# Layer norm sums over channels: added on GpSimd in float32, then two bfloat16 halves through the ones matmul

## What was changed

The six convolution tiles are added on GpSimd in float32 as they come, five adds for each block. The last add is made twice, once rounded to bfloat16 (half 0) and once in float32, and half 1 is their difference, in bfloat16. TensorE then needs two matmuls of ones for each block of the mean. For the variance the same is done with the squares of blocks 0 and 1; block 2 keeps its six. The casts on VectorE are gone, and what they stood around, the convolution of the sample tokens (`sample`), stands alone. Since the halves and the sum lie where the squares go, ScalarE's squares wait for the last half of the mean. The adds stand in GpSimd's order between the weight loads.

```diff
+                if what == "mean":
+                    p.wait_ge(*g_sum.at(l, "mean half", 1, b))
+                    chain(out[:, 0:n], range(2), lambda k: ones_t[:], lambda k: mean_half(k, lo, hi), True, key)
+                elif b < 2:
+                    p.wait_ge(*g_sum.at(l, "var half", 1, b))
+                    chain(out[:, 0:n], range(2), lambda k: ones_t[:], lambda k: var_half(k, b, n), True, key)
+                else:
+                    p.wait_ge(*a_ln.at(l, "sq", 2, b))
+                    chain(out[:, 0:n], range(6), lambda k: ones_t[:], lambda k: sil_v[:, k, lo:hi], True, key)
...
             def centred(l, b):
                 lo, hi = cb(l, b)
+                a.wait_ge(*g_sum.at(l, "mean half", 1, 2))
...
-            def conv(l, j):
-                for b in range(3):
-                    lo, hi = cb(l, b)
-                    if b == 2:
-                        sample(l, j)
-                    v.wait_ge(*a_conv.at(l, j, b))
-                    e.tensor_copy(out=sil_v[:, j, lo:hi], in_=conv_v(l)[:, j, lo:hi]).then_inc(*v_conv.up(l, "cast", j, b))
...
                     if conv_at(l, j, b) is not None:
-                        conv(l, conv_at(l, j, b))
+                        sample(l, conv_at(l, j, b))
...
-                conv(l, 5)
+                sample(l, 5)
...
+                l, n = divmod(i, len(TILES) // L)
+                if n in (12, 14, 16, 18, 21):
+                    mean_sums(l, {12: 1, 14: 2, 16: 3, 18: 4, 21: 5}[n])
+                if n == 21:
+                    for b in range(2):
+                        var_sums(l, b)
...
+            def mean_sums(l, j):
+                for b in range(3):
+                    lo, hi = cb(l, b)
+                    acc, new = mean_acc(lo, hi), conv_v(l)[:, j, lo:hi]
+                    if j == 1:
+                        g.wait_ge(*a_conv.at(l, 0, b))
+                    else:
+                        g.wait_ge(*g_sum.at(l, "mean", j - 1, b))
+                    g.wait_ge(*a_conv.at(l, j, b))
+                    if b == 2:
+                        g.wait_ge(*v_conv.at(l, "sample", j))
+                    if j == 5:
+                        e.tensor_tensor(out=mean_half(0, lo, hi), in0=acc, in1=new, op=ALU.add).then_inc(*g_sum.up(l, "mean half", 0, b))
+                        g.wait_ge(*g_sum.at(l, "mean half", 0, b))
+                    e.tensor_tensor(out=acc, in0=acc if j > 1 else conv_v(l)[:, 0, lo:hi], in1=new, op=ALU.add).then_inc(*g_sum.up(l, "mean", j, b))
+                    if j == 5:
+                        g.wait_ge(*g_sum.at(l, "mean", j, b))
+                        e.tensor_tensor(out=mean_half(1, lo, hi), in0=acc, in1=mean_half(0, lo, hi), op=ALU.subtract).then_inc(*g_sum.up(l, "mean half", 1, b))
+
+            def var_sums(l, b):
...
+                for i, j in enumerate(JO):
+                    g.wait_ge(*a_ln.at(l, "sq", j, b))
...
+                    if i == 5:
+                        e.tensor_tensor(out=var_half(0, b, n), in0=acc, in1=new, op=ALU.add).then_inc(*g_sum.up(l, "var half", 0, b))
+                        g.wait_ge(*g_sum.at(l, "var half", 0, b))
+                    e.tensor_tensor(out=acc, in0=old, in1=new, op=ALU.add).then_inc(*g_sum.up(l, "var", i, b))
+                g.wait_ge(*g_sum.at(l, "var", 5, b))
+                e.tensor_tensor(out=var_half(1, b, n), in0=acc, in1=var_half(0, b, n), op=ALU.subtract).then_inc(*g_sum.up(l, "var half", 1, b))
```

More of the change, by code:

```diff
@@ L298, in build_program @@
         lnr_v = lambda lo, hi: Uf(LNR_O + lo, hi - lo)
+        mean_acc = lambda lo, hi: Uf(3 * (W // 2) + lo, hi - lo)
+        mean_half = lambda i, lo, hi: sil_v[:, 1 + i, lo:hi]
+        var_acc = lambda b, n: Uf(LNR_O + CUTS[b], n)
+        var_half = lambda i, b, n: Ub((LNR_O + W + 16, LNR_O + CUTS[2])[b] + i * (WB // 2), n)
         sct_h = Uf(TB_O, WB + 2)
@@ L530, in channels @@
                 out = bank(key)
-                p.wait_ge(*(v_conv.at(l, "cast", 5, b) if what == "mean" else a_ln.at(l, "sq", 2, b)))
-                chain(out[:, 0:hi - lo], range(6), lambda k: ones_t[:], lambda k: sil_v[:, k, lo:hi], True, key)
+                n = hi - lo
+                if what == "mean":
[7 more added lines that the diff above has]
+                    chain(out[:, 0:n], range(6), lambda k: ones_t[:], lambda k: sil_v[:, k, lo:hi], True, key)
             def variances(l, b):
@@ L1329, in load @@
                 e.dma_start(out=wb_t[:, i % NWB, 0:nt * nk * 128].rearrange("p (t c) -> p t c", t=nt), in_=src).then_inc(*s_w[i % NWB].up(i, by=16))
+            def mean_sums(l, j):
[17 more added lines that the diff above has]
+            def var_sums(l, b):
+                lo, hi = cb(l, b)
+                n = hi - lo
+                acc = var_acc(b, n)
+                for i, j in enumerate(JO):
+                    g.wait_ge(*a_ln.at(l, "sq", j, b))
+                    if i == 0:
+                        continue
+                    if i > 1:
+                        g.wait_ge(*g_sum.at(l, "var", i - 1, b))
+                    new, old = sil_v[:, j, lo:hi], acc if i > 1 else sil_v[:, JO[0], lo:hi]
+                    if i == 5:
[4 more added lines that the diff above has]
+                e.tensor_tensor(out=var_half(1, b, n), in0=acc, in1=var_half(0, b, n), op=ALU.subtract).then_inc(*g_sum.up(l, "var half", 1, b))
             def loads(n):
```

## The program it belongs to

```python
g = glu_a * jax.nn.sigmoid(glu_b)
cb, new_conf = causal_dwconv(st_conf, g, conf_dw)      # 31 taps
cb = layernorm(cb + conf_dw_b, conf_ln_g, conf_ln_b)
y_b = jax.nn.silu(cb) @ conf_pw + conf_pw_b

def layernorm(x, g, b):
    mu = jnp.mean(x, axis=-1, keepdims=True)
    var = jnp.mean(jnp.square(x - mu), axis=-1, keepdims=True)
    return (x - mu) * lax.rsqrt(var + EPS) * g + b
```

## Where the time went without the edit

| what | value |
|---|---|
| median of 3 runs | 3059.73 us (3058.34 to 3060.42) |
| the profiled execution: its own time | 3058.99 us |
| the profiled execution: span of the slowest core | 3057.3 us (cores 3048.9 to 3057.3) |
| granted TensorE clock, by core | 0.995 to 0.996 |
| TensorE busy | 2998.3 us, 98% |
| VectorE, ScalarE, GpSimd busy | 58%, 28%, 15% |
| share of the chain that ended last | TensorE 93%, VectorE 2%, DMA 2%, ScalarE 1%, issue 1% |

### One profiled run, no edit

How to read it: one execution, slowest core, us unless ns; L and a number is a source line. 1 busy time by engine, 2 the same in 40 slices (tenths; PEclk the granted TensorE clock), 3 DMA queues, 4 the chain that set the end, 5 groups by cost and what they waited for, 6 DMA issues and landing times.

```text
span 3057.3 us, 57419 instructions; the slowest of 8 cores (3048.9 to 3057.3 us)
## 1 busy us (share of the span) xinstructions
PE 2998.3 (98%) x20787; PEld 1947.8 (64%) x20787; DVE 1758.4 (58%) x3755; ACT 864.2 (28%) x1692; POOL 463.7 (15%) x681
## 2 busy tenths in 40 slices
PE   7899999999999999999999999999999999999997
PEld 4566666666666666666666666666666666666664
DVE  3465437656565656656544753565656565665656
ACT  4132123212121213306541412231212131331465
POOL 0000141100000000006320002301010000001531
PEclk9999999999999999999999999999999999999998
DMA  8635635544444444444356357346454544344443
GB/s 196 138 74 89 104 50 100 96 76 75 76 76 76 76 76 72 77 78 67 59 104 129 61 90 114 66 84 99 73 82 73 85 80 79 70 79 78 70 70 126
DMA packets 122565, 263.20 MB, mean 86 GB/s; under 512 B 36272, under 2 KB 64432, under 8 KB 122288
## 3 DMA queue, kind: packets, MB, share of 16 engines
q0 software_dynamic: 74112, 213.48, 41.9%
q1 hardware_dynamic: 43152, 39.06, 4.9%
q10 hardware_dynamic: 5024, 6.98, 0.9%
HBM read 449.11 MB, written 15.97 MB: 152 GB/s over the span
## 4 chain that ended last, share of the span: by engine, by line
PE 93%; DVE 2%; DMA 2%; ACT 1%; issue 1%; SPq 0%; ACTq 0%; DVEq 0%; POOL 0%; POOLq 0%
PE ps L399 85%; PE ps L586 6%; PE ps L500 1%; DMA h<-xT 1%; DMA wb<-w_up 1%; DVE h L1224 0%; DVE xa L1130 0%; DMA wb<-w_in 0%; DVE xb L1130 0%; SPq L1420 0%; DMA xb<-U 0%; ACT L712 0%; ACTq L730 0%; ACT U L707 0%; DVE U L955 0%
## 5 line engine op out<-in xcount | busy, mean ns | idle before, releaser
L399 PE MATMUL ps<-xa,wb 128*128 128x364 bf16 (+6 forms) x8736 | 1335.4, 315 | 22.1 <-DMA wb<-w_in 14.7
L399 PE MATMUL ps<-xb,wb 128*128 128x364 bf16 (+6 forms) x8736 | 1311.0, 312 | 2.4 <-DMA wb<-w_up 2.3
L399 PEld LDWEIGHTS ps<-xa,wb 128*128 128x128 bf16 x8736 | 851.7, 98 | 493.9 <-issue 30.6
L399 PEld LDWEIGHTS ps<-xb,wb 128*128 128x128 bf16 x8736 | 851.7, 98 | 451.0 <-issue 6.1
L1171 DVE SCALAR_TENSOR_TENSOR U<-ps,cstt,U 128x348 f32<-128x348 f32 (+3 forms) x1056 | 610.1, 578 | 226.0 <-ACT U L831 138.8
L831 ACT ACTIVATE U<-ps,cstt 128x364 f32<-128x364 f32 (+2 forms) x528 | 292.0, 553 | 1250.7 <-PE ps L399 1250.6
L1123 DVE TENSOR_TENSOR h<-ps,h 128x364 f32<-128x364 f32 (+4 forms) x672 | 349.4, 523 | 418.8 <-PE ps L399 273.2
L1329 POOL DMA_DIRECT2D wb<-w_up x176 | 93.6, 532 | 1041.2 <-PE ps L399 1041.2
L1361 POOL TENSOR_TENSOR U<-U 128x364 f32<-128x364 f32 (+4 forms) x231 | 198.9, 862 | 273.1 <-ACT U L813 250.9
L813 ACT ACTIVATE U<-h 128x364 bf16<-128x364 f32 (+4 forms) x270 | 133.8, 496 | 263.8 <-DVE h L1123 209.8
L1164 DVE COPY ps<-ps 128x2 f32<-128x2 f32 x296 | 49.9, 168 | 225.1 <-ACT U L831 224.9
(11 more groups left out here) (122 smaller groups left out, 1343.3 us busy)
## 6 DMA issues: line engine op xcount, KB each, us to landing
wb<-w_up POOLq DMA_DIRECT2D x176, 512.0 KB, 5.2
wb<-w_in POOLq DMA_DIRECT2D x68, 512.0 KB, 6.5
wb<-w_down POOLq DMA_DIRECT2D x64, 448.0 KB, 5.3
wb<-w_out POOLq DMA_DIRECT2D x32, 512.0 KB, 5.9
wb<-w_down POOLq DMA_DIRECT2D x32, 512.0 KB, 5.5
wb<-ple_gate POOLq DMA_DIRECT2D x32, 512.0 KB, 5.3
h<-xT SPq DMA_DIRECT2D x8, 728.0 KB, 12.5
yT<-h SPq DMA_DIRECT2D x8, 728.0 KB, 3.3
```

The lines of the kernel that those rows point to most:

```text
L399: ins = e.matmul(out, lhsT=lhs(k), rhs=rhs(k), start=first and k == ks[0], stop=key is not None and k == ks[-1])
```

## Timing with the edit

The edit hardly moved the run time (-0.2%).

The changed kernel takes 3054.12 us against 3060.09 us for the kernel before, medians of 16 runs each: 6.0 us less. The ratio is 0.998, 95% interval 0.9972 to 0.9988, so it is faster by 0.2%, somewhere between 0.12% and 0.28%. (In some runs of every kernel a die of the chip is disturbed and shows a lower clock; medians count these runs, ratios leave them out, and a time called undisturbed is the median without them: 3053.66 against 3059.26 us here, 5.6 us less.)

A forecast was written before the change was run, and what follows sets the result against it. TensorE, busy 98% of the span, was taken to bound the kernel where the change acts. Removed matmuls 5.8 us plus the casts' wait 1.3 us made 7.1 us, giving 3052.6 us, range 3050.8 to 3056.5.

The forecast's parts named there:

- 40 matmuls at 0.146 us, 5.8 us: Mean and variance chains of both layer norms: TensorE loses 40 matmuls of ones, 0.146 us each, 5.8 us in all.
- The casts, 1.3 us, one wait only: Layer 0, second tile of diagonals: without VectorE's casts TensorE's 1.28 us wait goes; no other convolution wait hangs on casts.
- The results of GpSimd are there in time: Layer norms: 72 GpSimd adds, 62 us; the last variance sums end at 1720 to 1723, wanted about 1723 to 1725 us.
- The prediction's case for a slower kernel: Both layers: GpSimd and VectorE adds slow each other, four waits of 4 us, about 3069 us; slower by over 0.2%: 0.09.

## Looking back

### Why the prediction was right, and where it was not

The forecast was 3052.6 us, faster, and 3054.12 us was measured: faster by 6.0 us where 7.1 us had been forecast. That is 0.18% to 0.2%, on the line between "faster by over 0.2%", which had been given 0.62, and "within 0.2%", which had 0.29. The main cause is the one named: TensorE sets the end of the kernel and loses 40 matmuls of ones, which were worth 5.8 us. But two of the other steps were wrong, one by 1.7 us too little and one by 2.4 us too much. That the total came so near is in part luck.

**40 matmuls at 0.146 us, 5.8 us: right.** Two kernels without waits at this place, which differ in layer 1 by 20 such matmuls, differ there by 2.91 us, 0.146 us each.

**The casts, 1.3 us, one wait only: the mechanism was right, the size too small.** The step said that without VectorE's casts the wait for the second tile of diagonals (the stationary operand of a convolution chain) goes, and that no other convolution shows a wait that hangs on a cast. In layer 1 the trace of the kernel before has two more, 0.29 us ahead of the second chain and 1.45 us ahead of the fifth. The way is longer there: the casts hold up `mix`, VectorE's multiply that makes the convolution's input; `mix` releases eight transfers that ScalarE issues; ScalarE takes the next sigmoid only when it has issued them, and the diagonals wait for that. Ahead of the fifth chain TensorE waited 0.88 to 1.72 us on all cores before, and on none after. With the casts alone taken out of the kernel before, the time fell to 3057.0 us and the stretches, from the first convolution chain to the end of the norm, by 2.96 us in the two layers. Ahead of the fifth chain it took a slow issue besides (5.9 to 6.7 us instead of 5.0): with casts and a normal issue nobody waited, and without casts an issue of up to 7.3 us, at the second chain, made nobody wait either.

**The results of GpSimd are there in time: right, but the wrong question.** GpSimd got 70 adds (the prediction counted 72). It ended its last variance add at 1720.14 us, the early end of the 1720 to 1723 forecast. TensorE wanted the halves at 1721.62, earlier than the 1723 to 1725 forecast, so there were 1.5 us to spare. The step failed in asking only when the sums are ready. It passed over what the adds do to VectorE, which prepares the tiles of block 2 meanwhile. While GpSimd adds, VectorE's operations with two operands in SBUF, or copying in SBUF, take up to twice their time and more: the two tap multiply-adds 2.38 us instead of 1.27, a product 1.20 instead of 0.54, a copy of 18 columns 0.85 instead of 0.17. The centring of block 2 starts 5.1 us behind VectorE's gate multiply instead of 2.4, ScalarE's squares with it, and TensorE waits for them 0.98 us in layer 0 and 1.45 us in layer 1. With the variance adds left out and TensorE's work unchanged, both waits went and the time fell from 3054.1 to 3050.4 us (the stretches by 2.8 us). The prediction's case for a slower kernel did name VectorE and GpSimd slowing each other, but had the halves late, by 4 us; what came late were ScalarE's squares of block 2.

The Trainium skill, "SBUF — State Buffer", section "Who interferes with whom", says that VectorE and GpSimd share a pair of SBUF ports, which is an exclusive lock, and that a VectorE instruction with two SBUF inputs contends with a GpSimd one that reads SBUF. The trace agrees: the product of 1.20 us starts at 1719.34, the last GpSimd operation beside it, the subtraction that makes half 1, runs from 1719.27 to 1720.14, and the product ends at 1720.54, 0.40 us later; VectorE's operations with one operand in PSUM kept their 0.53 us beside such adds.

**Sum.** Forecast: 5.8 + 1.3 = 7.1 us. From the traces of the slowest cores: 5.8 for the matmuls, 1.28 + 0.11 us in layer 0 and 0.29 + 1.45 us in layer 1 for the waits for diagonals that went, less 0.98 + 1.45 us for the two new waits for squares, makes 6.5 us. The stretches of the same two cores differ by 6.6 us, those of all cores by 6.5 us in the mean, and the kernel's time by 6.0 us. The parts also say what the halves of the change are worth. The mean's half alone, with the casts gone, takes 3052.6 us, ratio to before 0.9976. The variance's half, put on top, takes 16 matmuls away (2.3 us) and pays for them with the waits (2.4 us): the stretches end 0.26 us longer, the kernel at 3054.1 us. On its own in the kernel before it reached 3057.1 us, ratio 0.9991 with an interval that ends at 1.0.

### What to carry to other kernels

- When work moves to GpSimd, its finish time is half the question. Look at which VectorE operations run beside it, whether they read two operands from SBUF, and who waits behind them; here 13 us of variance adds in a layer cost VectorE 2.7 us ahead of the one operation that TensorE needed next.
- Shortening a chain on the engine that sets the end uses up the slack of every path that feeds it. Before counting 8 matmuls as won, list what each later chain waits for and by how much it was early: the squares were early enough with either half of the change and late with both.
- An operation taken off an engine can be worth more than its time, and one put back can cost more than it had given: taking 36 casts of 0.35 us off VectorE let `mix` start 2.7 us sooner at the place that counted, and the same casts put back beside the adds cost some 20 us.

### What the runs showed of the hardware

With the casts put back into the changed kernel, a wait of 2.20 us was followed by a slow convolution chain: 96 matmuls in 5.45 us instead of 3.77. The windows view of core 2 in that run gives the granted clock for it (the columns: stretch, length, then busy us and instructions of PE, PEld, DVE, ACT and POOL, granted clock, DMA share, GB/s):

```profile
112.00:117.00 5.00, 3.15 (x21) 1.76 (x19) 3.82 (x7) 1.03 (x2) 1.10 (x2) 1.00 0.59 103
...
119.00:122.70 3.70, 3.70 (x72) 2.50 (x64) 0.65 (x3) 1.12 (x2) 1.35 (x2) 0.71 0.60 122
122.80:128.00 5.20, 5.20 (x34) 3.18 (x35) 4.71 (x7) 0.56 (x2) 1.72 (x2) 1.00 0.18 47
```

The mean granted clock of that chain is about 0.7, part at the lower of the two levels, 1.2 GHz, and part at 2.4 GHz; on both sides it is 1.00. It happened on seven of the eight cores at this chain, after waits of 1.97 to 2.22 us, and not on core 3 after one of 2.00 us; in layer 1 on three cores, after waits of 2.3 to 3.0 us; and never behind the diagonals' shorter waits, up to 1.9 us, in the same run. So a wait of about 2 us can cost 1.7 us more than itself. Behind the longer waits for the squares in that run, 2.4 to 3.2 us, a stretch at 0.50 followed on four of the eight cores in layer 0 and on five in layer 1. In the kernel before, on core 6, the first chain of layer 0 stands behind a wait of 8.8 us: the granted clock was 0.50 from 84 to 92 us, and its 96 matmuls took 6.07 us.

A batch of eight transfers issued by ScalarE, always of the same shape, takes 4.9 to 5.5 us to issue in most places and up to 7.3 us in a few, and these move when the program changes. ScalarE does nothing else meanwhile: in the kernel before it stood idle for 7.36 us around an issue of 6.47 us.

Which of VectorE and GpSimd is slowed depends in these traces on which began first. In the changed kernel, core 4, layer 1, a VectorE product of two SBUF tiles began at 1714.61 us, 0.01 us ahead of a GpSimd add: it kept its 0.54 us, and the add took 1.26 us instead of 0.88.
